# Projection and compressed branch of native sparse attention in one stage, four key tiles moved between the parts of the branch

## The edit

The two stages become one block with one barrier. The stage first runs 12 feature-major tiles (q, kc, vc), then the token-major values. The four key tiles have their own buffers and semaphores: the first is multiplied after the hidden layers and before the second compression matmuls, the others after the scores of tiles 1, 3 and 5. Their weights are loaded between the stores of the compressed probabilities, their high parts made and their results kept by ScalarE between the exponentials. The ring of exponential buffers has 3 places (4 before), the score banks 2 (3 before), the selection batches come at steps 3 and 5 (5 and 7 before), and the one-hot mask is made at the end, in the memory of the probability buffers, once these are stored.

```diff
+class Projection:
...
+    FIRST_TILES, Q_TILES = FM_TILES - 4, HEADS * DH // P
...
+    def load_key(self, sp, n):
+        if n:
+            sp.wait_ge(self.key_w_ready, n)
+        sp.dma_start(self.key_raw[:], self.w_fm[self.FIRST_TILES + n].rearrange("p (k c) -> p k c", k=KD)).then_inc(self.key_loaded, 16)
...
+    def split_key(self, act, n):
+        act.wait_ge(self.key_loaded, 16 * (n + 1))
+        if n >= 2:
+            act.wait_ge(self.key_done, n - 1)
+        self.nc.scalar.activation(self.key_hi[n % 2][:], self.key_raw[:], ACT.Copy).then_inc(self.key_w_hi, 1)
+
+    def keep_key(self, act, n):
+        act.wait_ge(self.key_done, n + 1)
+        which, c = divmod(n, 2)
+        first = 4 + 2 * c
+        for g in range(2):
+            for rows in range(2):
+                last = self.nc.scalar.activation(self.nsa.kT[64 * rows:64 * rows + 64, which, 2 * c + g, :],
+                                                 pair(self.chip.banks[64 * g:64 * g + 64, first:first + 2, :]), ACT.Copy)
+        last.then_inc(self.key_kept, 1)
...
+    def scalar(self, act):
+        self.split(act, 0)
+        self.split(act, 1)
+        for n in range(self.FIRST_TILES):
+            self.keep(act, n)
+            if n + 2 < self.FIRST_TILES:
+                self.split(act, n + 2)
+            if n == self.Q_TILES - 1:
+                self.split_values(act, 0)
+        self.split_values(act, 1)
+        self.split_key(act, 0)
         for p in range(2):
             for t in range(NT):
-                keep_values(p, t)
-
-    @block.gpsimd
-    def _(pool):
-        with pool.Fori(0, ROUNDS) as i:
-            for c in range(2):
-                pool.wait_ge(w_hi_done, i * 2 + (c + 1))
-                nc.gpsimd.tensor_tensor(w_lo[c][:], raw[c][:], w_hi[c][:].bitcast(F32), ALU.subtract).then_inc(w_ready, 1)
+                self.keep_values(act, p, t)
...
+    def low_key(self, pool, n):
+        pool.wait_ge(self.key_w_hi, n + 1)
+        if n >= 2:
+            pool.wait_ge(self.key_done, n - 1)
+        self.nc.gpsimd.tensor_tensor(self.key_lo[n % 2][:], self.key_raw[:], self.key_hi[n % 2][:].bitcast(F32),
+                                     ALU.subtract).then_inc(self.key_w_ready, 1)
...
+    def key_product(self, pe, n):
+        pe.wait_ge(self.key_w_ready, n + 1)
+        if n >= 2:
+            pe.wait_ge(self.key_kept, n - 1)
+        feature_major_product(self.nc, self.chip, 4 + 2 * (n % 2), self.key_hi[n % 2], self.key_lo[n % 2]).then_inc(self.key_done, 1)
...
+    PAIRS, RING, BATCH = CMP_LEN // 2, 3, 2
...
+        proj.sync(sp)
+        sp.wait_ge(proj.product_done, proj.FIRST_TILES)
+        proj.load_key(sp, 0)
         sp.dma_start(w1[:, 0], cmp_w1[0]).then_inc(k_loaded, 16)
         sp.dma_start(pe_in[:], cmp_pe).then_inc(k_loaded, 16)
         sp.dma_start(w2[:], cmp_w2).then_inc(k_loaded, 16)
         sp.dma_start(w1[:, 1], cmp_w1[1]).then_inc(v_loaded, 16)
-        for s, t in enumerate(ORDER):
+
+        def store(s):
+            t = ORDER[s]
             sp.wait_ge(gated, s + 1)
             sp.dma_start(p_cmp_out[t * P:(t + 1) * P, :, 0:NCMP], pg[s % 2][:, :, 0:NCMP]).then_inc(stored[s % 2], 16)
 
+        for n in range(1, 4):
+            proj.load_key(sp, n)
+            store(2 * n - 2)
+            store(2 * n - 1)
+        store(NT - 2)
+        store(NT - 1)
...
+        proj.gpsimd(pool)
+        pool.wait_ge(proj.value_done, 2 * NT)
...
+            if s in (0, 2, 4):
+                proj.low_key(pool, s // 2 + 1)
...
+        for b in range(2):
+            pool.wait_ge(stored[b], 16 * (NT // 2))
+        nc.gpsimd.memset(nsa.onehot[:], 0.0).then_inc(onehot_filled, 1)
+        pool.wait_ge(onehot_filled, 1)
+        nc.gpsimd.affine_select(
+            out=nsa.onehot[:].rearrange("r g (j k) -> r g j k", k=SLC_LEN),
+            in_=nsa.onehot[:].rearrange("r g (j k) -> r g j k", k=SLC_LEN), compare_op=ALU.not_equal, fill=1.0,
+            base=0, pattern=[[-NSLC, GROUPS], [-1, NSLC], [0, SLC_LEN]], channel_multiplier=1).then_inc(onehot_made, 1)
...
+        proj.key_product(pe, 0)
...
+            b, t = s % 2, ORDER[s]
+            if s == 0:
+                pe.wait_ge(kc_ready, 2)
+            if s == 1:
                 pe.wait_ge(vc_ready, 1)
-            if s >= 3:
-                pe.wait_ge(biased, s - 2)
+            if s >= 2:
+                pe.wait_ge(biased, s - 1)
...
-        for s in range(NT):
-            scores(s)
+        for n in range(1, 4):
+            scores(2 * n - 2)
+            scores(2 * n - 1)
+            proj.key_product(pe, n)
+        scores(NT - 2)
+        scores(NT - 1)
...
+        proj.split_key(act, 1)
         act.wait_ge(compressed, 2)
-        value = banks[0:NCMP, 5, 0:KVW].rearrange("n (g d) -> n g d", d=DH)
+        value = banks[0:NCMP, 3, 0:KVW].rearrange("n (g d) -> n g d", d=DH)
         nc.scalar.activation(nsa.vc[:, :, 0:DH], value, ACT.Copy).then_inc(vc_hi, 1)
+        proj.keep_key(act, 0)
...
+            if s in (1, 3):
+                proj.split_key(act, s // 2 + 2)
+            if s in (2, 4, 6):
+                proj.keep_key(act, s // 2)
...
-            if s >= 4 and (s - 3) % BATCH == 0 and (s - 3) // BATCH <= BATCHES:
-                select((s - 3) // BATCH - 1)
+            if s >= 3 and (s - 3) % BATCH == 0 and (s - 3) // BATCH < BATCHES:
+                select((s - 3) // BATCH)
...
-        stage(nsa_projection_stage, nsa, a["nsa_w_fm"], a["nsa_w_tok"])
-        stage(nsa_compressed_stage, nsa, a["cmp_pe"], a["cmp_w1"], a["cmp_w2"], p_cmp)
+        stage(nsa_projection_stage, nsa, a["nsa_w_fm"], a["nsa_w_tok"], a["cmp_pe"], a["cmp_w1"], a["cmp_w2"], p_cmp)
```

More of the change, by code:

```diff
@@ L1561, in projection_raw @@
     return [chip.at(f"proj_raw_{c}", 164 + 4 * j, [P, KD, P]) for j, c in enumerate("ab")]
[L1564 to L1574, removed]
-    WIDTHS = [KVW, KVW + GATES]
[L1577 to L1595, removed]
-            for c in range(2):
[L1597 to L1661, removed]
@@ new lines, with __init__, value_bank, sync @@
+class Projection:
+    WIDTHS = [KVW, KVW + GATES]
+    FIRST_TILES, Q_TILES = FM_TILES - 4, HEADS * DH // P
+    def __init__(self, nc, chip, nsa, w_fm, w_tok):
+        sem = lambda n: chip.semaphore(f"proj_{n}")
+        self.nc, self.chip, self.nsa, self.w_fm, self.w_tok = nc, chip, nsa, w_fm, w_tok
+        self.loaded, self.value_loaded = ([sem(f"{n}_{c}") for c in "ab"] for n in ("loaded", "value_loaded"))
+        self.w_hi_done, self.w_ready, self.product_done, self.kept = (
+            sem(n) for n in ("w_hi_done", "w_ready", "product_done", "kept"))
+        self.value_w_hi, self.value_w_ready, self.value_done, self.value_kept = (
+            sem(n) for n in ("value_w_hi", "value_w_ready", "value_done", "value_kept"))
+        self.key_loaded, self.key_w_hi, self.key_w_ready, self.key_done, self.key_kept = (
+            sem(n) for n in ("key_loaded", "key_w_hi", "key_w_ready", "key_done", "key_kept"))
+        self.raw = projection_raw(chip)
+        self.w_hi = [chip.at(f"proj_hi_{c}", 172 + 8 * j, [P, KD, P], F32R) for j, c in enumerate("ab")]
+        self.w_lo = [chip.at(f"proj_lo_{c}", 176 + 8 * j, [P, KD, P], F32R) for j, c in enumerate("ab")]
+        raw_at, hi_at = (116, 132), (124, 176)
+        self.value_raw = [chip.at(f"proj_value_raw{p}", raw_at[p], [P, KD, self.WIDTHS[p]]) for p in range(2)]
+        self.value_lo = [chip.at(f"proj_value_lo{p}", raw_at[p], [P, KD, self.WIDTHS[p]], F32R) for p in range(2)]
+        self.value_hi = [chip.at(f"proj_value_hi{p}", hi_at[p], [P, KD, self.WIDTHS[p]], F32R) for p in range(2)]
+        self.key_raw = chip.at("proj_key_raw", 187, [P, KD, P])
+        self.key_hi = [chip.at(f"proj_key_hi{c}", 191 + 4 * c, [P, KD, P], F32R) for c in range(2)]
+        self.key_lo = [chip.at(f"proj_key_lo{c}", 199 + 4 * c, [P, KD, P], F32R) for c in range(2)]
+    def value_bank(self, t):
+        return (t + 4) % 8
+    def load_key(self, sp, n):
+        if n:
+            sp.wait_ge(self.key_w_ready, n)
+        sp.dma_start(self.key_raw[:], self.w_fm[self.FIRST_TILES + n].rearrange("p (k c) -> p k c", k=KD)).then_inc(self.key_loaded, 16)
+    def sync(self, sp):
+        for p in range(2):
+            first = KD * KVW * p
+            sp.dma_start(self.value_raw[p][:], self.w_tok[:, first:first + KD * self.WIDTHS[p]].rearrange("p (k n) -> p k n", k=KD)
+                         ).then_inc(self.value_loaded[p], 16)
+        for n in range(2, self.FIRST_TILES):
+            sp.wait_ge(self.w_ready, n - 1)
+            sp.dma_start(self.raw[n % 2][:], self.w_fm[n].rearrange("p (k c) -> p k c", k=KD)).then_inc(self.loaded[n % 2], 16)
+    def split(self, act, n):
+        if n >= 2:
+            act.wait_ge(self.loaded[n % 2], 16 * (n // 2))
+            act.wait_ge(self.product_done, n - 1)
+        self.nc.scalar.activation(self.w_hi[n % 2][:], self.raw[n % 2][:], ACT.Copy).then_inc(self.w_hi_done, 1)
+    def split_values(self, act, p):
```

(152 more changed lines are left out.)

16 lines of the change are left out of this document (5 added, 11 removed).

## What the kernel has to compute

```python
proj = x @ w_in                                  # x: 1024 x 1024
q, kc, vc, ks, vs, kw, vw, gl = jnp.split(proj, NSA_SPLITS, axis=-1)
gates = jax.nn.sigmoid(gl)
kcmp = compress_blocks(kc, cmp_pe[0], cmp_w1[0], cmp_w2[0])   # gelu MLP over 63 blocks of 32 tokens
vcmp = compress_blocks(vc, cmp_pe[1], cmp_w1[1], cmp_w2[1])
s_cmp = jnp.einsum('btghd,bngd->bghtn', q, kcmp) * scale
p_cmp = masked_softmax(s_cmp, cmp_mask)
imp = jnp.einsum('bghtn,nj->bgtj', p_cmp, cmp_to_slc_weights(n_cmp, n_slc))
_, sel = lax.top_k(score, n_sel)                 # score: imp, with forced and invalid blocks set
# then attention over the selected blocks (ks, vs) and over a window (kw, vw)
```

## Where the time went without the edit

| | |
|---|---|
| median of 3 runs | 3109.92 us |
| profiled execution | 3114.57 us, span 3112.6 us |
| PE busy over the span | 2846.9 us (91%) |
| 183 to 264 us (end of projection): PE, ACT busy | 80.78, 27.08 us of 81.00, granted clock 1.00 |
| 264 to 303 us (hidden layers): PE busy | 33.23 us of 39.00, clock 0.91 |
| 303 to 369 us (tiles of the compressed branch): PE, ACT, DVE, POOL busy | 22.14, 44.98, 45.99, 32.56 us of 66.00, clock 0.64 |
| first operation of the attention stage | 370.54 us |

### Profiler output for the unedited kernel

The page is one execution under the profiler, slowest core; times in us unless marked ns, Lnnn a source line. Parts: engine busy times, 40 slices in busy tenths (PEclk is TensorE's granted clock), DMA queues, the critical chain, the costliest instruction groups (busy, mean ns, idle before and its releaser), DMA issues. The chain is left out here.

```text
span 3112.6 us, 36448 instructions
## 1 busy us (share of the span) xinstructions
PE 2846.9 (91%) x13446; PEld 2278.3 (73%) x13446; DVE 1491.5 (48%) x1850; ACT 1374.7 (44%) x2326; POOL 1380.2 (44%) x812
## 2 busy tenths in 40 slices
PE   6999399989898699999899889999997799998998
PEld 5886366666666578888687777788776688886887
DVE  2000688787875445554555511321455445555543
ACT  3231677676764344444334332311243444443332
POOL 1221544443435576666355332011445766663554
PEclk8999599999999899999999999999998899999999
DMA  3110200000004322222355321333553122223553
GB/s 115 47 36 15 59 9 10 6 9 8 9 4 158 100 75 81 82 82 82 137 171 179 115 81 41 137 127 130 194 175 132 54 81 82 82 82 109 191 178 124
DMA packets 122950, 279.31 MB, mean 90 GB/s; under 512 B 41954, under 2 KB 58658, under 8 KB 115746
## 3 DMA queue, kind: packets, MB, share of 16 engines
q1 hardware_dynamic: 122788, 277.18, 26.0%
HBM read 216.39 MB, written 60.75 MB: 89 GB/s over the span
## 5 line engine op out<-in xcount | busy, mean ns | idle before, releaser
L612 POOL TENSOR_TENSOR ffn_down_w_lo<-ffn_down_raw_w,ffn_down_w_hi 128x1024 fp32r<-128x1024 f32 x88 | 214.3, 2438 | 263.2 <-ACT ffn_down_w_hi L496 263.1
L659 DVE TENSOR_TENSOR ffn_down_p_lo<-ffn_down_raw_p,ffn_down_p_hi 128x512 fp32r<-128x512 f32 x88 | 213.8, 2435 | 204.2 <-ACT ffn_down_p_hi L501 204.1
L759 PE MATMUL banks<-ffn_down_w_hi,ffn_down_p_hi 128*128 128x512 f32 x704 | 220.1, 394 | 18.4 <-DVE ffn_down_p_lo L659 14.9
L2211 DVE TENSOR_TENSOR att_pT_lo<-banks,att_pT_hi 128x512 fp32r<-128x512 f32 (+1 forms) x296 | 202.1, 689 | 65.1 <-ACT att_pT_hi L2128 50.7
L2128 ACT ACTIVATE att_pT_hi<-banks 128x512 fp32r<-128x512 f32 (+1 forms) x296 | 175.7, 596 | 115.4 <-PE banks L2291 114.0
L759 PE MATMUL banks<-ffn_down_w_lo,ffn_down_p_hi 128*128 128x512 f32 x704 | 218.6, 392 | 0.0
L759 PE MATMUL banks<-ffn_down_w_hi,ffn_down_p_lo 128*128 128x512 f32 x704 | 218.4, 392 | 0.0
L496 ACT ACTIVATE ffn_down_w_hi<-ffn_down_raw_w 128x1024 fp32r<-128x1024 f32 x88 | 93.3, 1060 | 273.6 <-PE banks L759 158.7
L2204 DVE TENSOR_REDUCE att_negmax<-banks 128x1 f32<-128x640 f32 (+7 forms) x256 | 179.0, 702 | 48.6 <-PE banks L2260 47.1
L1010 POOL TENSOR_TENSOR up_z_lo<-up_s,up_z_hi 128x1536 fp32r<-128x1536 f32 x44 | 156.5, 3557 | 83.8 <-ACT up_z_hi L911 83.8
L1004 POOL TENSOR_TENSOR up_y_lo<-up_raw,up_y_hi 128x1024 fp32r<-128x1024 f32 x44 | 105.9, 2407 | 180.1 <-ACT up_y_hi L904 180.1
(11 more groups left out here) (328 smaller groups left out, 7872.7 us busy)
## 6 DMA issues: line engine op xcount, KB each, us to landing
up_raw<-in_ffn_w_up SPq DMA_DIRECT2D x44, 1024.0 KB, 4.8
ffn_down_raw_w<-in_ffn_w_down SPq DMA_DIRECT2D x88, 512.0 KB, 3.6
gated<-up_cg SPq DMA_DIRECT2D x44, 512.0 KB, 2.6
ffn_down_raw_p<-gated SPq DMA_DIRECT2D x88, 256.0 KB, 3.7
sg_down_raw_w<-in_sg_w_out SPq DMA_DIRECT2D x32, 512.0 KB, 3.6
out_raw_w<-in_nsa_w_out SPq DMA_DIRECT2D x16, 512.0 KB, 3.6
ffn_down_x<-x_mid SPq DMA_DIRECT2D x16, 512.0 KB, 5.2
v_raw<-in_sg_w_v SPq DMA_DIRECT2D x16, 512.0 KB, 3.5
```

The lines of the kernel that those rows point to most:

```text
L612: self.nc.gpsimd.tensor_tensor(self.w_lo[s][:], self.raw_w[j % 2][:], self.w_hi[s][:].bitcast(F32), ALU.subtract).then_inc(self.w_lo_done, 1)
L659: self.nc.vector.tensor_tensor(lo[:], self.p_raw(j), hi[:].bitcast(F32), ALU.subtract).then_inc(self.p_lo_done, 1)
L759: last = nc.tensor.matmul(self.chip.banks[:, b + d, :], p[:, t * P:(t + 1) * P], w[s][:, d * HALF:(d + 1) * HALF], start=(f == 0 and x == ...
L2211: nc.vector.tensor_tensor(pT_lo[n % 2][0:rows, :], banks[0:rows, 4 + n % 2, :], pT_hi[n % 3][0:rows, :].bitcast(F32), ALU.subtract).then_i ...
```

## Forecast, written ahead of the run

Projection was taken as bound by TensorE, the compressed branch as paced by ScalarE's exponentials. Terms of +60.3 and -48.5 us gave near +12 us, so 3122 us, range 3110 to 3134.

## Timing with the edit

Change in run time: +0.53%.

The changed kernel takes 3130.76 us (median of 5 runs, 3123.23 to 3135.65); the kernel before, in 5 runs, 3116.16 us. The ratio is 1.0053, with a 95% interval of 1.003 to 1.0075. The profiled execution took 3123.23 us, 8.7 us more than the one before (3114.57 us).

What follows compares the result with a forecast made beforehand.

Steps and rivals of the forecast that it cites:

- What is taken away: Projection, bound by TensorE: four products leave (43.5 us) and about 5 us of stage boundary and first-weight wait go; together -48.5 us.
- The first key product on the path: Between hidden layer and scores: the first key product stands on the path, +10.9 us.
- ScalarE's splits and copies: Between the exponentials: ScalarE splits and keeps keys, three times 4.1 us and twice 1.05 us, +14.4 us.
- The waits for two loads: Third and fourth key tile loads queue behind stores of tiles 1 and 3: about 14 us each, +18 net.
- 18 + 4 = 22: Compressed branch: 18 us net for the load waits, about 4 for the selection or products at half clock.
- The tail: Stage end: the one-hot mask is made only after the last store lands, 5.4 + 3.5 + 4.1 us, +13.
- In sum: Whole change: +60.3 us put back on the path, 48.5 us taken away, near +12 us.
- The strongest case for the other side: Key loads early, or beside VectorE's waits, cost 4 us each, not 14: sum about -8, 3102 us; over 0.3% faster: 0.1.
- The rival reading: Middle part, posed for the experiments: full products between scores hold the tiles, loads hidden; cutting three products gains 25 to 30 us.

## Afterwards

### Why the prediction was right, partly by errors that cancel

The change made the kernel 0.5% slower (ratio 1.0053, interval 1.003 to 1.0075; 3130.76 us against a forecast of 3122, range 3110 to 3134). Of the 8.8 us above the forecast 6.2 are its base: it added 12 us to 3109.92 us, the median of three runs of the kernel before, and five runs have 3116.16 us. The main cause of the outcome: 43.5 us of TensorE work were moved out of a stretch bound by TensorE into one where ScalarE sets the pace. There the work came with loads that were queued behind the stores of the tiles (a store issued at 288.85 us, the load behind it at 289.40 us), and ScalarE stood still for 28.3 us waiting for two of them. With nothing changed but the issue order of these loads, the attention stage started 15.1 us earlier and the kernel took 3112.53 us, ratio 0.9992 to the kernel before: the loss was gone. The end of the stage came second: with only the mask made before the last tile the ratio was 1.0012.

Step by step:

- **What is taken away** was put at 48.5 us: four products of 10.9 us and about 5 us of stage boundary. The mark at the end of the hidden layers came 49.6 us earlier (302.54 to 252.97 us). Right.
- **The first key product on the path** was put at 10.9 us. The way from the hidden layers to the first exponential grew by 11.5 us. With this product alone cut to 6 of its 48 matmuls the attention stage started 8.6 us earlier, of 9.5 us left out. Right.
- **ScalarE's splits and copies** were put at 14.4 us. In the trace three times four copies take about 4.1 us each and two splits 1.06 us. With the last four copies moved behind the last exponentials the attention stage started 4.2 us earlier: these stood on the path in full. For the earlier ones no run shows it.
- **The waits for two loads** were put at 14 us each: GpSimd's two products behind the last exponential, the store's issue, and a load of 3.2 us behind a store of 5.4 us. The trace has 13.47 and 14.83 us. The chain is right, its total is partly luck. The load was put at 8.6 us and landed 5.3 and 5.5 us after its issue; and VectorE's reciprocal, which the forecast gave no wait, started 3.3 and 4.6 us after the exponentials had ended, since VectorE first takes the next tile's scores, and these stand behind a key product. With 42 of the 48 matmuls of the last three products left out, the two load waits were 4.9 us shorter. The forecast then took off 10 us of earlier waits for VectorE, 18 in all. In fact ScalarE still waited 6.0 us for VectorE, before the second last tile, so waits grew by 28.3 + 6.0 - 9.9 = 24.4 us, against 18 + 4 = 22 of the forecast. That step was 2 us short. The key loads issued right behind a store landed 5.4 us after their issue (median), those issued earlier 3.9 us. The Trainium skill, page "DMA: Bandwidth & Descriptors", section "Queues, rings and completion order", says that each DMA engine takes the descriptors of a ring in their order; these times fit that, though no run separates it from other causes.
- **The tail** was put at 13 us. GpSimd did wait 5.0 us for the last store and then take 3.5 + 4.1 us for the mask, 12.7 us from its last product to the end of the mask, but the way from the last exponential to the attention stage grew by 8.7 us only. The step that was mis-sized is this one. Before, VectorE's second selection held the last tile's reciprocal back for 3.5 us (exponentials ended at 361.1, the reciprocal came at 364.6 us), and since the change has this selection two steps earlier, that wait went away (362.4 and 362.7 us). This gave back 3.3 us, and the way from the end of GpSimd's work to the attention stage, 1.0 us where it was 1.8 us, another 0.8 us. The forecast counted neither. This is read from the two traces; no run moves the selection alone. With the mask made before the last tile the attention stage started 7.8 us earlier, and the way from the last exponential to it was 9.4 us shorter.
- **In sum** the forecast had +12 us; the start of the attention stage moved by +10.0 us in the traces, since the 2 us missing in the waits and the 4 us too many in the tail nearly cancel. The main cause was as forecast; that the sum came within 2 us is luck.

The strongest case for the other side was that each of the two loads costs 4 us and not 14, with 3102 us. The condition was not met, and the experiment that met it, loads issued early, gave 3112.53 us (the kernel before beside it 3112.45) and not 3102: the waits for loads did not vanish with nothing in their place. The tiles then waited 19.1 us for VectorE, which waited for scores behind the third product. The rival reading, that TensorE's products between the scores hold the tiles, explains the smaller part: with 42 of 48 matmuls of three products left out, the attention stage started only 5.3 us earlier, and ScalarE still waited 23.4 us for loads.

One thing stays open. The ratio of the runs stands for about 16 us, the traces for 10 us at the start of attention and nothing behind it; 10 us (0.3%) is just inside the interval. The profiled execution of the changed kernel, 3123.23 us, is the fastest of its five, 7.5 us below their median, and no trace shows one of the others. The edited kernels, with ten runs each (four for the one with both edits), give ratios that go with their traces: with the first product cut, attention starts 1.9 us later than before and the ratio is 1.0007; with the short three products, 5.9 us later and 1.0022; with both the loads and the mask early, 13.3 us earlier and 0.9955. So scatter in five runs is the likelier reading, but no run settles it.

### What to carry to other kernels

Before moving work into the idle time of one engine, list what it brings to the others: its loads, its splits, its copies out. Follow each load to its place in the issuing queue. A load that stands behind a store waits for everything that the store waits for, and if the engine that needs the load is also the one that feeds the store, it stands still for the whole loop. Here a change of issue order was worth 15.1 us, more than the 12.6 us of wait and mask at the end of the stage, and only with both undone did the fused stage win (0.9955).

A term of a serial sum is not what its removal gives: 28.3 us of waits removed gave 15.1 us, and 12.6 us of wait and mask taken from the end gave 9.4 us there, because something else ended next in each place. And a wait forecast as a chain is checked link by link: here the total of 14 us was met with one link 3 us too long and another missing.

### What the runs showed of the hardware

TensorE lost clock in the load waits, and the products behind them took longer. The changed kernel in stretches (us, length, busy time and count, granted clock as a share of 2.4 GHz, DMA share, GB/s):

```profile
269.30:281.00 11.70, 11.70 (x57) 1.00 0.00 1
281.00:298.00 17.00, 2.77 (x25) 0.69 0.41 92
298.00:313.00 15.00, 14.71 (x70) 0.90 0.16 36
313.00:329.00 16.00, 1.36 (x13) 0.66 0.30 65
329.00:345.00 16.00, 15.95 (x67) 0.80 0.15 33
```

After 14.5 us of idle TensorE the third product took 12.3 us (298.29 to 310.63 us) and the fourth 13.9 us (329.05 to 342.95 us), where one at full clock takes 10.9 us. Their first matmuls show it: the pair of 512 columns at 298.29 us took 1.22 us, later pairs 0.62 us, about the factor of two between the 1.2 and 2.4 GHz levels. How long the lower level stayed differed between traces of the same matmuls: the third product took 13.8 us with only the mask moved, where nothing ahead of it was changed.

One addition on VectorE took five times its usual time. In the timeline of the changed kernel, VectorE in the first fence and GpSimd in the second:

```profile
303.88 1.99 DVE L2004 TENSOR_TENSOR cmp_score<-cmp_score,cmp_imp 128x128 f32<-128x128 f32 x1
...
306.22 0.39 DVE L2006 TENSOR_TENSOR cmp_score<-cmp_score,cmp_imp 128x128 f32<-128x128 f32 x1
```

```profile
303.64 1.98 POOL L1831 TENSOR_TENSOR cmp_pg<-cmp_e,gates 128x1008 f32<-128x1008 f32 x1
```

Two additions of one shape took 1.99 and 0.39 us; the slow one ended 0.25 us after GpSimd's product did. The Trainium skill, page "SBUF — State Buffer", section "SBUF: two separate sides", says that VectorE and GpSimd share a pair of ports as an exclusive lock, and that a VectorE operation with two inputs in SBUF waits while a GpSimd operation that reads SBUF holds it. The trace agrees.

The kernel before has such slow operations too, and more of them where they count. In its second selection, VectorE first and GpSimd in the second fence:

```profile
356.51 1.95 DVE L1929 TENSOR_TENSOR cmp_score<-cmp_score,cmp_imp 128x128 f32<-128x128 f32 x1
358.49 1.86 DVE L1930 TENSOR_SCALAR cmp_imp<-cmp_imp 128x128 f32<-128x128 f32 x1
...
364.57 0.25 DVE L1912 RECIPROCAL cmp_inv<-cmp_den 128x16 f32<-128x16 f32 x1
```

```profile
356.35 1.87 POOL L1776 TENSOR_TENSOR cmp_e<-cmp_e,cmp_inv 128x1008 f32<-128x1008 f32 x1 [1.70 <-DVE cmp_inv L1912]
358.30 1.92 POOL L1782 TENSOR_TENSOR cmp_pg<-cmp_e,gates 128x1008 f32<-128x1008 f32 x1
```

The second of these took 1.86 us, and 0.28 us in the changed kernel, where no GpSimd product ran beside it. The two together cost about 3.1 us, which is most of the 3.5 us by which this selection held the last tile's reciprocal back. So these slow operations have a part in the tail that the forecast got wrong; no run tests it alone.

The issue of a load right behind a store was slower too: the key load at 289.40 us took 0.99 us to issue, and in the run with the loads issued early one with nothing right ahead of it 0.33 us.
